# ALiBi distance bias: from bias tables to extra contraction rows, with a delayed second half in the norm and rotation step

**Trace summary.** How to read it: one execution, slowest core, us unless ns; L and a number is a source line. 1 busy time by engine, 2 the same in 40 slices (tenths; PEclk the granted TensorE clock), 3 DMA queues, 4 the chain that set the end, 5 groups by cost and what they waited for, 6 DMA issues and landing times.

```text
span 3458.1 us, 35714 instructions; the slowest of 8 cores (3416.7 to 3458.1 us)
## 1 busy us (share of the span) xinstructions
PE 3004.4 (87%) x13072; PEld 1223.5 (35%) x13072; DVE 770.5 (22%) x1117; ACT 1389.9 (40%) x1684; POOL 201.3 (6%) x206
## 2 busy tenths in 40 slices
PE   3698988899898989899688887888999999993995
PEld 2232333333333333243233333333344444441442
DVE  4011011111111111101522225333121221220233
ACT  7155362726364554636255553555511111110111
POOL 0100000000000000000000000000012211111000
PEclk9987999999999999999999999999999999996998
DMA  5710303020110203030111112100278888777333
GB/s 197 86 13 1 37 1 37 1 31 7 25 13 13 25 0 37 1 37 1 15 12 13 13 13 25 10 9 7 25 73 75 79 80 79 74 73 134 122 122 134
DMA packets 319513, 151.09 MB, mean 44 GB/s; under 512 B 307824, under 2 KB 308336, under 8 KB 313072
## 3 DMA queue, kind: packets, MB, share of 16 engines
q0 software_dynamic: 309152, 88.65, 26.0%
q1 hardware_dynamic: 10192, 60.16, 5.4%
HBM read 212.26 MB, written 16.78 MB: 66 GB/s over the span
## 4 chain that ended last, share of the span: by engine, by line
PE 76%; ACT 8%; DVE 6%; DMA 5%; issue 4%; POOL 0%; ACTq 0%; SPq 0%; DVEq 0%; POOLq 0%
PE psA L296 22%; PE psB L751 10%; PE psA L751 10%; PE psB L533 6%; PE psA L515 6%; PE psB L537 6%; DMA scr<-x 4%; PE psB L692 3%; PE psB L695 3%; PE psA L678 3%; PE psA L519 2%; PE psA L520 1%; ACT scr L682 1%; DMA obg<-w_out 1%; PE psA L810 1%
## 5 line engine op out<-in xcount | busy, mean ns | idle before, releaser
L296 PE MATMUL psA<-uT,wsl 128*128 128x512 bf16 x3328 | 780.8, 398 | 39.0 <-DMA wsl<-w_in 27.9
L524 ACT ACTIVATE scr<-psA,scr 128x1024 bf16<-128x1024 f32 x512 | 565.2, 1112 | 276.1 <-PE psA L520 173.9
L296 PEld LDWEIGHTS psA<-uT,wsl 128*128 128x128 bf16 x3328 | 336.7, 102 | 475.1 <-issue 148.1
L533 PE MATMUL psB<-scr 128*128 128x512 bf16 x1024 | 394.6, 385 | 49.2 <-ACT scr L524 38.1
L537 PE MATMUL psB<-scr,cid 128*128 128x512 bf16 x1024 | 395.1, 386 | 14.6 <-ACT scr L543 14.1
L515 PE MATMUL psA<-scr 128*128 128x512 bf16 (+2 forms) x1024 | 334.6, 388 | 5.1 <-ACT scr L524 3.7
L682 ACT ACTIVATE scr<-psA 128x1024 bf16<-128x1024 f32 x256 | 258.9, 1021 | 89.4 <-PE psA L678 89.3
L278 POOL DMA_DIRECT2D wsl<-w_in x116 | 133.2, 1150 | 2642.6 <-PE psA L296 2059.3
L751 PE MATMUL psA<-uT,wsl 128*128 128x512 bf16 x1024 | 226.2, 379 | 0.0
L751 PE MATMUL psB<-uT,wsl 128*128 128x512 bf16 x1024 | 226.2, 379 | 0.0
L692 PE MATMUL psB<-scr 128*128 128x512 bf16 x512 | 195.5, 382 | 21.0 <-ACT scr L682 19.4
(11 more groups left out here) (117 smaller groups left out, 2546.8 us busy)
## 6 DMA issues: line engine op xcount, KB each, us to landing
wsl<-w_in POOLq DMA_DIRECT2D x116, 512.0 KB, 7.7
scr<-x SPq DMA_DIRECT2D x32, 1024.0 KB, 6.8
out<-scr SPq DMA_DIRECT2D x16, 1024.0 KB, 4.8
scr<-scr SPq DMA_DIRECT2D x32, 256.0 KB, 5.5
wsl<-w_proj_a POOLq DMA_DIRECT2D x32, 256.0 KB, 7.1
wsl<-w_proj_b POOLq DMA_DIRECT2D x32, 256.0 KB, 6.8
oag<-w_out POOLq DMA_DIRECT2D x8, 512.0 KB, 16.7
obg<-w_out POOLq DMA_DIRECT2D x8, 512.0 KB, 37.5
```

Of the source, the lines that this page charges most:

```text
L296: r = e.matmul(PS[j][:, 0:bs], lhsT=wsl4[:, i, kc, :], rhs=rhs_fn(kc, tb), start=(kc == 0), stop=(kc == kcn - 1))
L524: P.op("act", lambda e: e.activation(out=pp_ap, in_=pair_ap(b0), func=AF.Exp, scale=float(slope), bias=abias), reads=[PSb[b0], PSb[b1], ab ...
L533: P.op("pe", lambda e, m=m, p_ap=p_ap, st=st, sp_=sp_: e.matmul(PS[PVB[m]][:, :], lhsT=vv[:, kb * 128:(kb + 1) * 128], rhs=p_ap, start=st, ...
```

**Starting point.**

| what | value |
|---|---|
| time, median of 3 runs | 3430.22 us (3429.88 to 3430.33) |
| profiled execution: its own time | 3460.06 us |
| profiled execution: span of the slowest core | 3458.1 us |
| TensorE matmul busy | 3004.4 us, 87% of the span, 13072 instructions |
| ScalarE busy | 1389.9 us, 40% |
| VectorE busy | 770.5 us, 22% |
| share of the chain that ended last, bias matmuls L519 and L520 | 2.2% and 1.5% |
| TensorE at L628 waiting for VectorE's L626 | 89.2 us in 40 waits, longest 2.9 us |
| exponential of branch A (L524) | 512 times, mean 1112 ns |

**Task.**

```python
def diff_attention(q, k, v, lam, slopes):          # branch A, two maps m per head
    ...
        s = jnp.einsum('bhmqd,bhmkd->bhmqk', qi, k).astype(jnp.float32) * scale
        s = s - slopes[:, None, None, None] * jnp.abs(pi[:, None] - pos[None, :])
        p = jax.nn.softmax(s, axis=-1)
        w = p[:, :, 0] - lam * p[:, :, 1]
        return jnp.einsum('bhqk,bhkd->bhqd', w.astype(v.dtype), v)
...
        bq = rms_norm(bq.reshape(B, S, B_HEADS, B_HEAD_DIM), b_qnorm_g[l])   # branch B
        bk = rms_norm(bk.reshape(B, S, B_KV_HEADS, B_HEAD_DIM), b_knorm_g[l])
        bq = axial_rope(bq, row, col)
        bk = axial_rope(bk, row, col)
```

**Patch.** The tables cbias and abt and the bias operand of the exponential go. Four extra rows of q and k (in two copies with different signs) carry the query position and the key position, so that a matmul over 128 rows gives the bias left of the diagonal and one over 96 rows the bias right of it. A tile that crosses the diagonal is split by columns: what lies on either side is one matmul with 96 or 128 rows, and the 128 by 128 square on the diagonal is a matmul with 64 rows and one of the identity with a table of minus the distance. In the projection helper, an evacuation may hand back a second part, which is issued after the next block's matmuls; the norm and rotation of phase B uses it.

```diff
     def inproj_chunk(src_ap, kcn, rhs_fn, rhs_bufs_fn, ntb, bs, evac, bank_fn=gbank):
         i = load_w(src_ap, kcn, "w")
+        later = None
         for tb in range(ntb):
...
             P.op("pe", fn, reads=[wslb[i]] + rhs_bufs_fn(tb), writes=[PSb[j]])
-            evac(tb, j)
+            if later is not None:
+                later()
+            later = evac(tb, j)
+        if later is not None:
+            later()
...
-        P.op("sp", lambda e: [e.dma_start(out=ABT, in_=abt_d[:, :])], writes=[abtb], dma_key="c2")
-        P.op("pool", lambda e: [e.dma_start(out=Bm, in_=cbias_d[:, :])], writes=[Bmb], dma_key="c6")
...
                 if delta >= 128:
-                    lo, hi, mixed = 0, 128, False
+                    regions = [(0, BS, 128, False)]
                 elif delta <= -BS:
-                    lo, hi, mixed = 0, 96, False
+                    regions = [(0, BS, 96, False)]
                 else:
-                    lo, hi, mixed = 0, 64, True
-                acol = h * NDELTA + (delta + S - 128) // 128
-                abias = ABT[:, acol:acol + 1]
+                    sidx = (-delta) // 128
+                    regions = []
+                    if sidx > 0:
+                        regions.append((0, sidx * 128, 96, False))
+                    regions.append((sidx * 128, (sidx + 1) * 128, 64, True))
+                    if sidx < 3:
+                        regions.append(((sidx + 1) * 128, BS, 128, False))
                 b0, b1 = next_pair()
                 for m, j in ((0, b0), (1, b1)):
                     def fn(e, m=m, j=j):
-                        r = e.matmul(PS[j][:, :], lhsT=KX[m][0][lo:hi, kb * 128:(kb + 1) * 128],
-                                     rhs=QX[m][0][lo:hi, qb * BS:(qb + 1) * BS], start=True, stop=not mixed)
-                        if mixed:
-                            c0 = delta + 384
-                            e.matmul(PS[j][:, :], lhsT=ident, rhs=Bm[:, c0:c0 + BS], start=False, stop=False)
-                            r = e.matmul(PS[j][:, :], lhsT=ident, rhs=Bm[:, 896 + c0:896 + c0 + BS], start=False, stop=True)
+                        r = None
+                        for (c0, c1, kw_, dg) in regions:
+                            r = e.matmul(PS[j][:, c0:c1], lhsT=KX[m][0][0:kw_, kb * 128:(kb + 1) * 128],
+                                         rhs=QX[m][0][0:kw_, qb * BS + c0:qb * BS + c1], start=True, stop=not dg)
+                            if dg:
+                                r = e.matmul(PS[j][:, c0:c1], lhsT=ident, rhs=diagm, start=False, stop=True)
                         return r
...
-                P.op("act", lambda e: e.activation(out=pp_ap, in_=pair_ap(b0), func=AF.Exp, scale=float(slope), bias=abias),
-                     reads=[PSb[b0], PSb[b1], abtb], writes=[pp_b])
+                P.op("act", lambda e: e.activation(out=pp_ap, in_=pair_ap(b0), func=AF.Exp, scale=float(slope)),
+                     reads=[PSb[b0], PSb[b1]], writes=[pp_b])
...
                 P.op("dve", lambda e: e.tensor_tensor(out=sqb[s][0], in0=raw[s][0], in1=raw[s][0], op=ALU.mult),
                      reads=[raw[s][1]], writes=[sqb[s][1]])
+                return lambda: part2(tb, s)
+
+            def part2(tb, s):
                 P.op("pe", lambda e: e.matmul(PS[SC[0]][:, :], lhsT=ones, rhs=sqb[s][0], start=True, stop=True),
                      reads=[cidb, sqb[s][1]], writes=[PSb[SC[0]]])
```

More of the change, by code:

```diff
@@ L202, in build_nc @@
     fg_d = din("fgb", [128, D])
-    cid_d = din("cident", [128, 384])
-    cbias_d = din("cbias", [128, 2 * 896])
+    cid_d = din("cident", [128, 512])
     NDELTA = (2 * S - 128 - 512) // 128 + 1
-    abt_d = din("abt", [128, 8 * NDELTA])
     qaug_d = din("qaug", [128, S])
@@ L227, in build_nc @@
     wsl4 = wsl.rearrange("p (n k c) -> p n k c", n=NW, k=KC)
-    CID = sb("cid", [128, 384], BF16)
+    CID = sb("cid", [128, 512], BF16)
     ident = CID[:, 0:128]
@@ L231, in build_nc @@
     swapm = CID[:, 256:384]
+    diagm = CID[:, 384:512]
     PCOL = sb("pcol_s", [128, 19], F32)
@@ L425, in phase_A @@
         sg, sgb = cv.take(S * 2, BF16, "sg")
-        Bm, Bmb = cv.take(2 * 896 * 2, BF16, "Bm")
-        ABT, abtb = cv.take(8 * NDELTA * 4, F32, "abt")
         PP = [cv.take(2 * BS * 2, BF16, f"PP{i}") for i in range(2)]
@@ L514, in fn @@
                     def fn(e, m=m, j=j):
-                        r = e.matmul(PS[j][:, :], lhsT=KX[m][0][lo:hi, kb * 128:(kb + 1) * 128],
-                                     rhs=QX[m][0][lo:hi, qb * BS:(qb + 1) * BS], start=True, stop=not mixed)
-                        if mixed:
-                            c0 = delta + 384
-                            e.matmul(PS[j][:, :], lhsT=ident, rhs=Bm[:, c0:c0 + BS], start=False, stop=False)
-                            r = e.matmul(PS[j][:, :], lhsT=ident, rhs=Bm[:, 896 + c0:896 + c0 + BS], start=False, stop=True)
+                        r = None
[4 more added lines that the diff above has]
+                                r = e.matmul(PS[j][:, c0:c1], lhsT=ident, rhs=diagm, start=False, stop=True)
                         return r
-                    P.op("pe", fn, reads=[KX[m][1], QX[m][1], Bmb, cidb], writes=[PSb[j]])
+                    P.op("pe", fn, reads=[KX[m][1], QX[m][1], cidb], writes=[PSb[j]])
                 pp_ap, pp_b = PP[i % 2]
-                P.op("act", lambda e: e.activation(out=pp_ap, in_=pair_ap(b0), func=AF.Exp, scale=float(slope), bias=abias),
-                     reads=[PSb[b0], PSb[b1], abtb], writes=[pp_b])
+                P.op("act", lambda e: e.activation(out=pp_ap, in_=pair_ap(b0), func=AF.Exp, scale=float(slope)),
+                     reads=[PSb[b0], PSb[b1]], writes=[pp_b])
             def pvsm(i, qb, kb):
@@ L894, in make_consts @@
         swap[i, partner] = 1.0
-    cident = np.concatenate([ident, ones, swap], axis=1).astype(np.float32)
+    pj = np.arange(128, dtype=np.float32)
+    diag = -np.abs(pj[None, :] - pj[:, None])
+    cident = np.concatenate([ident, ones, swap, diag], axis=1).astype(np.float32)
     j = np.arange(512, dtype=np.float64)[None, :]
@@ L927, in make_consts @@
     t = np.arange(S)
-    jl = t % 512
-    ja = (256 * (jl // 256)).astype(np.float32)
-    jb = (jl % 256).astype(np.float32)
+    hi = (256 * (t // 256)).astype(np.float32)
+    lo = (t % 256).astype(np.float32)
+    one = np.ones(S, np.float32)
     qaug = np.zeros((128, S), np.float32)
-    qaug[64], qaug[65] = ja, jb
-    qaug[96], qaug[97] = -2.0 * ja, -2.0 * jb
     kaug = np.zeros((128, S), np.float32)
-    kaug[64] = kaug[65] = kaug[96] = kaug[97] = 1.0
+    qaug[64], qaug[65], qaug[66], qaug[67] = hi, lo, -one, -one
+    qaug[96], qaug[97], qaug[98], qaug[99] = -2 * hi, -2 * lo, 2 * one, 2 * one
+    for r0 in (64, 96):
+        kaug[r0], kaug[r0 + 1], kaug[r0 + 2], kaug[r0 + 3] = one, one, hi, lo
     return cident, cbias, crope.reshape(128, 256), abt, qaug, kaug
@@ L954, in make_in_maps @@
         "w_proj_b": f(w_proj_b).reshape(1024, D), "w_out": f(w_out).reshape(D, D),
-        "pcol": pcol, "lamv": lamv, "fgb": fgb, "cident": cident, "cbias": cbias, "crope": crope, "abt": abt, "qaug": qaug, "kaug": kaug,
+        "pcol": pcol, "lamv": lamv, "fgb": fgb, "cident": cident, "crope": crope, "qaug": qaug, "kaug": kaug,
     }
```

**Predicted.** TensorE was taken to bound branch A's attention in tiles across the diagonal. From 3430 us, minus 87 for columns, plus 3 for the delay, minus 3 for dropped loads, gave 3343 us, 8 times in 10 between 3315 and 3374.

**Outcome.** The kernel now needs 3.0% less time.

The kernel after takes 3327.62 us (median; 3430.22 us when the prediction was made), a ratio of 0.970 with a 95% interval of 0.9688 to 0.9712: 3% faster. The profiled execution took 3327.52 us, its slowest core 3325.7 us.

A forecast was written before the change was run, and what follows sets the result against it.

The forecast's parts named there:

- The columns: Branch A, tiles across the diagonal: 640 score columns instead of 1536 save 0.34 us a map, 256 times, about 87 us.
- ScalarE does not take the gain back: Branch A: the exponential sits on the other side of a tile that still needs about 1.9 us; no term in the sum.
- The delay of norm and rotation: Branch B projection: VectorE sets the pace; periods 6.19 to about 5.9 us, 5.4 us idle at chunk ends, about 3 us lost.
- my loss of 3 us: Branch B projection: the delayed second half costs 0.3 us more for each of 10 chunks, about 3 us.
- The way to slower: Branch A: short pieces expose weight loads at 0.32 us each, 1.12 us a map for 0.86, near 3497 us; slower 0.03.
- The switch of 64 rows: Branch A, tiles across the diagonal: entering and leaving 64 rows costs 0.10 us each, raising 0.27 to 0.47 us a map.
- The dropped loads: Kernel start: the bias loads that are no longer made give perhaps 3 us back.

**Why the prediction was right, and what in it was wrong.**

The forecast was 3343 us with a range of 3315 to 3374; measured were 3327.62 us. The main cause is the one that was named: in the 128 tiles across the diagonal TensorE streams 640 columns a map instead of 1536, and TensorE sets the time there. A map's scores went from 0.86 us to 0.49 us. Branch A as a whole went from 1503.8 to 1411.6 us on one core; with a bias operand of zeros put back into the exponential it took 1426.7 us, so that about 77 of the 92 us belong to the columns and 15 to the operand. With the columns of one of the two table matmuls taken out of the kernel before, and nothing else, branch A lost 44 us and the kernel 41 us, which shows the columns' price directly.

- **The columns: right in kind, 10 us too large.** I had 0.52 us for a map after the change and counted all 256 at a saving of 0.34 us, 87 us. A map measured 0.49 us, a little better, but not every tile gains. The two first tiles of a head gain only 0.35 us together, and not 1.5 us: the last block of the gate's evacuation (L399) is ahead of the first exponential on ScalarE. And the first crossing tile of the second query block goes from 2.58 to 2.20 us, while the others go from 2.58 to 1.84 us. In the kernel after, the timeline of a head's start shows the first of these, and what follows it:

```profile
534.25 0.63 ACT L399 ACTIVATE scr<-scr 128x512 f32<-128x512 f32 x1
534.78 1.00 ACT L528 ACTIVATE scr<-psA 128x1024 bf16<-128x1024 f32 x1
...
535.99 0.38 PE L521 MATMUL psA<-scr 96*128 96x128 bf16 x2 [1.85 <-ACT scr L528]
...
538.92 0.63 PE L537 MATMUL psB<-scr 128*128 128x512 bf16 x1
539.35 0.63 PE L541 MATMUL psB<-scr,cid 128*128 128x512 bf16 x1
539.77 0.63 PE L537 MATMUL psB<-scr 128*128 128x512 bf16 x1
```

  TensorE, done sooner with its scores, waits 1.85 us for the exponential (0.68 us before). From 537.30 to 540.70 us its granted clock is then 0.50, the lower of the two levels, 1.2 and 2.4 GHz, and matmuls start every 0.43 us instead of 0.22 us. Such a stretch stands at the start of six of the eight heads and takes about 1.5 us from each. The wait alone does not bring it: with the square on the diagonal over 128 rows TensorE waited longer there, 2.30 to 2.42 us, and at most one head in eight had the stretch. What decides it stays open.

- **Left out: the exponential itself gets shorter.** I wrote that ScalarE does not take the gain back and stopped there. Dropping the operand takes 91 ns from each of 512 exponentials (1112 to 1021 ns), and in the tiles off the diagonal TensorE does wait for them: their distance alternated between about 1.3 and 1.5 to 1.6 us before, and 1.3 and 1.48 us after. Put back as zeros, the operand cost branch A 15 us, and the sum had no term for it. The Trainium skill states this price: the page "ScalarE: Activation LUTs", section "What ACT_TABLE_LOAD costs", has about 93 ns for each operand that is a pointer to one value per partition. This case agrees, with 91 ns.

- **The delay of norm and rotation: the mechanism held, the sign of its small sum did not.** That VectorE sets the pace and that the waits would come back at the end of a chunk was right: 40 waits of 89.2 us became 30 of 81.7 us, the last of each chunk about 5 us. But I had periods of 5.9 us where 5.55 us were measured. VectorE's two operations for the next block, which had to wait for ScalarE's copy and started 1.14 us after the start of the last operation of the block before (1902.80 to 1903.94 in the kernel before), start after 0.61 us once the copy lies ready (1769.83 to 1770.44). Three such periods in each of 10 chunks make about 10 of the 12 us between my loss of 3 us and the measured gain: branch B went from 819.3 to 809.9 us, and with the delay alone undone the kernel took 3339.86 us, 12 us more than with it. The rest is not resolved. The clock is not the reason: the time at its lower level rose from 58.1 to 89.8 us of branch B, but TensorE stood idle in 2.4 us of it before and in 33.8 us after, so that its matmuls ran at that level for 56 us in both.

- **The way to slower did not come.** I had named short pieces that each expose their weight load, at 0.32 us each, with 3497 us in all, and 1.12 us for a map that took 0.49 us after the change. With the square on the diagonal over 128 rows, short pieces followed at 0.05 to 0.06 us, and the kernel took 3279.07 us.

- **The switch of 64 rows stayed and was priced rightly.** I put 0.20 us a map on it in the sum. With the square over 128 rows a tile across the diagonal took 1.43 us for 1.84 us, which is 0.20 us a map: 0.10 us on the way into 64 rows and 0.10 us on the way out. Branch A fell by 44 us with it, 1411.6 to 1367.7 us, of which some 8 us are the stretches at the lower clock named above. Pieces of 96 rows among 128 cost nothing more. The page "TensorEngine Tiling (Array Packing)" of the Trainium skill, section "Key Properties", says that a change of tiling mode drains TensorE. The price of the 64-row step fits this, but no run here shows that a drain is what it consists of.

- **The dropped loads: about 3 us, as forecast.** On core 2 alone nothing of it shows: TensorE's wait for the first weights was 23.8 us before and 26.0 us after. In the mean of the eight cores it was 26.6 us before and 23.3 us after. The three other kernels without these loads had means of 22.6 to 23.2 us, and the one that keeps them 25.3 us. The cores of one execution differ by 5 to 9 us, so this is a sign and not a proof.

The total of 3343 us lies 15 us from the measured time, and that is in part luck: the columns were 10 us too many, the exponential's 15 us were missing, and the delay was off by about 12 us, so the errors partly cancelled. Three things stay open: what decides whether a stretch at the lower clock follows a wait, why branch B spends more time at the lower clock with the new scores and no delay than in the kernel before (69 and 58 us, for 4 us of time) though its instructions are the same, and whether the loads gave their 3 us.

**What to carry to other kernels.**

Where TensorE sets a tile's time, a bias that is linear in the positions belongs in spare contraction rows, which cost nothing here (512 columns took 0.22 us over 128 rows as over 96), and only the square where the formula breaks needs a table: this took 77 us from a kernel of 3430 us. Keep such pieces at a row count that does not cost a step, since a 64-row piece among 128-row ones cost 0.20 us however few columns it had, and the kernel with 128 rows in its place was 45 to 49 us faster. When waits are moved off one engine, count the other engine's chain over the whole loop with its end: forty waits of 2.2 us became twenty of 1.5 us and ten of 5 us, and branch B gained only 9 to 13 us.

**What the runs showed of the hardware.**

- A bias operand of one value per partition costs an exponential of 128 by 1024 91 ns (1112 and 1021 ns), also when it holds only zeros.
- Matmuls of 128 columns, each with new weights, start every 0.05 to 0.06 us when all have 128 rows. With one 64-row piece among them the step into it and the step out of it cost 0.10 us more each, the same as with 512 columns.
- A wait of TensorE can be followed by a stretch at the lower clock, and need not be. After waits of 1.68 to 1.85 us at a head's start five or six of eight heads had 3.4 us at 1.2 GHz; with the same waits and a bias operand of zeros two of eight had it, and with waits of 2.30 to 2.42 us at most one. Branch B has a granted clock of 0.94 with its waits gathered into longer ones and 0.96 with them spread, though it takes less time: the added lower clock fell on 31 us in which TensorE was idle.
